# Banded attention by pairs of heads and halves of the queries, with alternately issued products

**Profiler page.** The page is one execution under the profiler, slowest core; times in us unless marked ns, Lnnn a source line. Parts: engine busy times, 40 slices in busy tenths (PEclk is TensorE's granted clock), DMA queues, the critical chain, the costliest instruction groups (busy, mean ns, idle before and its releaser), DMA issues. The chain is left out here.

```text
span 3086.4 us, 66249 instructions
## 1 busy us (share of the span) xinstructions
PE 3031.7 (98%) x25756; PEld 2962.7 (96%) x25756; DVE 2095.9 (68%) x3612; ACT 1582.3 (51%) x2760; POOL 605.3 (20%) x327
## 2 busy tenths in 40 slices
PE   9899999999999999999999999999999899999998
PEld 9799999999999799999999999999998799999898
DVE  4669788789996659888778886333255555555654
ACT  5364577655555654577655554222145354454443
POOL 1126377600001016477500000000020000000100
PEclk9999999999999999999999999999999899999999
DMA  5256655688896256655689994223242246565464
GB/s 189 81 162 186 183 164 163 197 260 288 288 370 204 88 158 194 191 164 162 191 286 317 312 318 148 90 95 93 91 117 76 73 148 194 171 192 176 144 196 144
DMA packets 172777, 560.62 MB, mean 182 GB/s; under 512 B 22480, under 2 KB 31440, under 8 KB 172000
## 3 DMA queue, kind: packets, MB, share of 16 engines
q1 hardware_dynamic: 172640, 558.83, 56.3%
HBM read 557.71 MB, written 1.05 MB: 181 GB/s over the span
## 5 line engine op out<-in xcount | busy, mean ns | idle before, releaser
L262 ACT ACTIVATE peer_e_hi<-raw 128x1024 fp32r<-128x1024 f32 x560 | 590.5, 1055 | 313.6 <-PE peer_e_out L1558 256.3
L266 DVE TENSOR_TENSOR ffn_lo<-raw,ffn_hi 128x1024 fp32r<-128x1024 f32 x256 | 312.9, 1225 | 470.8 <-ACT ffn_hi L262 470.8
L262 ACT ACTIVATE ffn_hi<-raw 128x1024 fp32r<-128x1024 f32 x264 | 279.2, 1061 | 531.5 <-PE ffn_acc L2843 337.4
L266 POOL TENSOR_TENSOR peer_e_lo<-raw,peer_e_hi 128x1024 fp32r<-128x1024 f32 x198 | 478.0, 2416 | 286.2 <-ACT peer_e_hi L262 285.6
L266 DVE TENSOR_TENSOR peer_e_lo<-raw,peer_e_hi 128x1024 fp32r<-128x1024 f32 x362 | 444.3, 1227 | 119.6 <-ACT peer_e_hi L262 115.8
L1554 PE MATMUL peer_e_out<-x_normed,peer_e_hi 128*128 128x256 f32 x2048 | 493.6, 283 | 0.0
L1555 PE MATMUL peer_e_out<-x_normed,peer_e_hi 128*128 128x256 f32 x2048 | 481.7, 278 | 0.0
L1624 PE MATMUL peer_e_out<-peer_h_pair,peer_e_hi 128*128 128x256 f32 x2048 | 477.7, 276 | 0.4 <-DVE peer_e_lo L266 0.4
L1625 PE MATMUL peer_e_out<-peer_h_pair,peer_e_hi 128*128 128x256 f32 x2048 | 477.5, 276 | 0.0
L1555 PEld LDWEIGHTS peer_e_out<-x_normed,peer_e_hi 128*128 128x128 f32 x2048 | 385.8, 188 | 0.0
L1554 PEld LDWEIGHTS peer_e_out<-x_normed,peer_e_hi 128*128 128x128 f32 x2048 | 385.3, 188 | 0.2 <-issue 0.2
(11 more groups left out here) (640 smaller groups left out, 6136.7 us busy)
## 6 DMA issues: line engine op xcount, KB each, us to landing
raw<-in_l_down SPq DMA_DIRECT2D x256, 512.0 KB, 3.6
raw<-in_l_up SPq DMA_DIRECT2D x256, 512.0 KB, 4.8
raw<-in_ffn_wi SPq DMA_DIRECT2D x176, 512.0 KB, 3.7
peer_e_ring<-in_w_mod SPq DMA_DIRECT2D x144, 512.0 KB, 5.3
raw<-in_ffn_wo SPq DMA_DIRECT2D x88, 512.0 KB, 3.6
raw<-in_l_peer_w_query SPq DMA_DIRECT2D x32, 512.0 KB, 3.5
raw<-in_w_in SPq DMA_DIRECT2D x26, 512.0 KB, 4.2
l_in_raw<-in_l_w_in SPq DMA_DIRECT2D x24, 512.0 KB, 4.4
```

What stands on the lines that cost most here:

```text
L262: return act.activation(hi, v, ACT.Copy)
L266: return eng.tensor_tensor(lo, v, hi.bitcast(F32), ALU.subtract)
```

**Old kernel.**

- time, median of 3 runs: 3085.26 us (3084.18 to 3092.69)
- profiled execution, its own time: 3088.12 us
- its span: 3086.4 us
- TensorE matmul busy: 3031.7 us (98%)
- VectorE busy: 2095.9 us (68%)
- ScalarE busy: 1582.3 us (51%)
- mean granted TensorE clock: 0.982
- first scores of the attention, last store begins: 2368.77 us, 2417.46 us
- first matmul of the stage after it: 2418.21 us

**Reference program.**

```python
A_HEADS_2, A_KV_HEADS, A_HEAD_DIM, WINDOW = 8, 2, 64, 128
...
    s_band = jnp.einsum('bnigrd,bnjgd->bgrnij', qb, kb).astype(jnp.float32) * scale
    s_ctx = jnp.einsum('bnigrd,blgd->bgrnil', qb, kc).astype(jnp.float32) * scale
...
    valid = (kpos >= 0) & (kpos < T) & (jnp.abs(kpos - qpos) <= WINDOW)
    s_band = jnp.where(valid, s_band, -jnp.inf)
    sink_l = jnp.broadcast_to(sink.astype(jnp.float32).reshape(1, G, R, 1, 1), s_band.shape[:-1] + (1,))
    p = jax.nn.softmax(jnp.concatenate([s_band, s_ctx, sink_l], axis=-1), axis=-1)
...
    o = (jnp.einsum('bgrnij,bnjgd->bnigrd', p[..., :nk].astype(vb.dtype), vb)
         + jnp.einsum('bgrnil,blgd->bnigrd', p[..., nk:nk + L].astype(vc.dtype), vc))
```

**Change tried.** A step j now takes two heads, 2p and 2p + 1, at one half of the queries. The two heads' matmuls are issued alternately: the scores in halves of 256 keys, the value products chunk by chunk, and the spreading of the inverse sums one after the other; the two heads lie in different rows or in different columns of TensorE. The store covers 128 rows by 128 queries, where it was 64 rows by 256. Both of a step's units now wait together, and the scores of step j + 1 stand ahead of the transpositions of step j - 1, where one of the two units stood behind them. The sinks of both heads come from one row, negated once ahead of the loop. Only the banded attention passes `less_sinks`; the other attention keeps its order. Lines without code are left out of the diff.

```diff
@@ -2063,19 +2063,23 @@
-    def __init__(self, qk, v, out, scale, sink=None):
-        self.qk, self.v, self.out, self.scale, self.sink = qk, v, out, scale, sink
-def attend(nc, K, name, heads, chunks_of, mask, beside):
-    units = [(h, t) for h in heads for t in range(TT)]
+    def __init__(self, qk, v, out, scale, sink=None, home=None):
+        self.qk, self.v, self.out, self.scale, self.sink, self.home = qk, v, out, scale, sink, home
+def attend(nc, K, name, heads, chunks_of, mask, beside, less_sinks=None):
+    pairs = less_sinks is not None
+    if pairs:
+        units = [(h, t) for p in range(0, len(heads), 2) for t in range(TT) for h in heads[p:p + 2]]
+    else:
+        units = [(h, t) for h in heads for t in range(TT)]
     J = len(heads)
     S_RING = 3
     with stage(nc, K.stages, name) as st:
@@ -2093,6 +2097,7 @@
         t_ps = st.ps("t", [P, 2, 512])
         o_ps = st.ps("o", [P, 2, 512])
         r_ps = st.ps("r", [P, 512])
+        sinks = st.sb("sinks", [P, J]) if pairs else None
         beside = beside(st)
         block = st.ctx.enter_context(nc.Block())
@@ -2101,6 +2106,11 @@
         def rows(h):
             return slice(base(h), base(h) + h.out.shape[0])
+        def both(j):
+            at = slice(j % TT * P, (j % TT + 1) * P)
+            return units[2 * j][0].home[:, at], at
         def of(j):
@@ -2124,6 +2134,20 @@
                     mm = pe.matmul(s_ps[:, n % S_RING, 0:widths[t]], q[:, t * P:(t + 1) * P], k[:, 0:widths[t]],
                                    start=i == 0, stop=i == len(h.qk) - 1)
                 mm.then_inc(scored, 1)
+            def score_both(j):
+                for n in (2 * j, 2 * j + 1):
+                    if n >= S_RING:
+                        pe.wait_ge(masked, n - S_RING + 1)
+                half = widths[j % TT] // 2
+                for at in range(0, 2 * half, half):
+                    for n in (2 * j, 2 * j + 1):
+                        h, t = units[n]
+                        q, k = h.qk[0]
+                        mm = pe.matmul(s_ps[:, n % S_RING, at:at + half], q[:, t * P:(t + 1) * P], k[:, at:at + half],
+                                       start=True, stop=True, skip_group_check=True)
+                mm.then_inc(scored, 2)
             def turn(n):
                 pe.wait_ge(exped, n // TT + 1)
@@ -2145,6 +2169,44 @@
                                    start=c == cs[0], stop=c == cs[-1])
                 mm.then_inc(product, 1)
+            def combine_both(j):
+                pe.wait_ge(copied, 2 * j + 2)
+                if j >= 2:
+                    pe.wait_ge(stored, j - 1)
+                cs = chunks_of[j % TT]
+                for c in cs:
+                    for n in (2 * j, 2 * j + 1):
+                        h = units[n][0]
+                        mm = pe.matmul(o_ps[rows(h), j % 2, 0:P], h.v(c), pt[:, n % 2, c],
+                                       start=c == cs[0], stop=c == cs[-1], skip_group_check=True)
+                mm.then_inc(product, 2)
+            def spread_both(j):
+                rec = of(j)[6]
+                pe.wait_ge(inverted, j + 1)
+                if j:
+                    pe.wait_ge(laid, j)
+                for i in range(2):
+                    h = units[2 * j + i][0]
+                    mm = pe.matmul(r_ps[rows(h), 0:P], rec[:, i:i + 1].to_broadcast([P, h.out.shape[0]]), K.ident[:],
+                                   start=True, stop=True, skip_group_check=True)
+                mm.then_inc(spread, 1)
+            def steps_by_pairs():
+                score_both(0)
+                for j in range(J + 2):
+                    if j + 1 < J:
+                        score_both(j + 1)
+                    if 1 <= j <= J:
+                        turn(2 * j - 2)
+                        turn(2 * j - 1)
+                        spread_both(j - 1)
+                        combine_both(j - 1)
+                    beside.tensor(pe, j)
             def spread_inverse(j):
                 h, rec = heads[j], of(j)[6]
                 pe.wait_ge(inverted, j + 1)
@@ -2155,6 +2217,9 @@
                                    rec[:, t:t + 1].to_broadcast([P, h.out.shape[0]]), K.ident[:], start=True, stop=True)
                 mm.then_inc(spread, 1)
+            if pairs:
+                steps_by_pairs()
+                return
             score(0)
             score(1)
             for j in range(J + 2):
@@ -2185,15 +2250,21 @@
                     dve.wait_ge(shifted, j - 1)
                 dve.tensor_tensor_reduce(m[:, n % 4, 0:widths[t]], s_ps[:, n % S_RING, 0:widths[t]],
                                          mask[:, t, 0:widths[t]], h.scale, LOWEST, ALU.add, ALU.max,
-                                         of(j)[0][:, t:t + 1]).then_inc(masked, 1)
+                                         of(j)[0][:, n % 2:n % 2 + 1]).then_inc(masked, 1)
             def shift(j):
                 sink = heads[j].sink
                 top, less, sink_at = of(j)[:3]
+                if pairs:
+                    first = 2 * (j // TT)
                 dve.wait_ge(masked, 2 * j + 2)
                 if j >= 2:
                     dve.wait_ge(exped, j - 1)
-                if sink is None:
+                if pairs:
+                    chain(dve.scalar_tensor_tensor(out=less, in0=top, scalar=-1.0, in1=sinks[:, first:first + 2],
+                                                   op0=ALU.mult, op1=ALU.min))
+                    dve.tensor_tensor(sink_at, less, less_sinks[:, first:first + 2], ALU.add).then_inc(shifted, 1)
+                elif sink is None:
                     dve.tensor_scalar(less, top, -1.0, None, ALU.mult).then_inc(shifted, 1)
                 else:
                     chain(dve.tensor_scalar(less, top, sink, -1.0, ALU.max, ALU.mult))
@@ -2214,9 +2285,16 @@
                 h = heads[j]
                 dve.wait_ge(product, 2 * j + 2)
                 dve.wait_ge(laid, j + 1)
+                if pairs:
+                    out, at = both(j)
+                    dve.tensor_tensor(out, o_ps[:, j % 2, 0:P], spread_rows[:, j % 2, 0:P], ALU.mult)\
+                        .then_inc(stored, 1)
+                    return
                 dve.tensor_tensor(h.out, o_ps[rows(h), j % 2, 0:T], spread_rows[rows(h), j % 2], ALU.mult)\
                     .then_inc(stored, 1)
+            if pairs:
+                chain(dve.tensor_scalar(sinks[:], less_sinks, -1.0, None, ALU.mult))
             for j in range(J + 2):
                 if j < J:
                     fuse(2 * j)
@@ -2235,9 +2313,10 @@
                 act.wait_ge(shifted, j + 1)
                 if j >= 2:
                     act.wait_ge(inverted, j - 1)
-                for t in range(TT):
-                    p = m[:, (2 * j + t) % 4, 0:widths[t]]
-                    ins = act.activation(p, p, ACT.Exp, bias=less[:, t:t + 1], accum_out=sums[:, t:t + 1])
+                for i in range(2):
+                    n = 2 * j + i
+                    p = m[:, n % 4, 0:widths[units[n][1]]]
+                    ins = act.activation(p, p, ACT.Exp, bias=less[:, i:i + 1], accum_out=sums[:, i:i + 1])
                 if heads[j].sink is not None:
                     ins = act.activation(sink_e, sink_at, ACT.Exp)
                 ins.then_inc(exped, 1)
@@ -2255,7 +2334,10 @@
                 act.wait_ge(spread, j + 1)
                 if j >= 2:
                     act.wait_ge(stored, j - 1)
-                act.activation(spread_rows[at, j % 2], r_ps[at, 0:T], ACT.Copy).then_inc(laid, 1)
+                if pairs:
+                    act.activation(spread_rows[:, j % 2, 0:P], r_ps[:, 0:P], ACT.Copy).then_inc(laid, 1)
+                else:
+                    act.activation(spread_rows[at, j % 2], r_ps[at, 0:T], ACT.Copy).then_inc(laid, 1)
             for j in range(J + 2):
                 if j < J:
@@ -3087,8 +3169,8 @@
                     return kv[:, c // TT, c % TT, 128 + g * WD:128 + (g + 1) * WD]
                 heads.append(Head([(qt[at:at + WD, i // 2], kt[at:at + WD, g])], v, mix[at:at + WD, i // 2],
-                                  WD ** -0.5, K.row("sink_2")[:, i:i + 1]))
-            attend(nc, K, "window", heads, [[0, 1, 2, 3]] * 2, mask, flow)
+                                  WD ** -0.5, K.row("sink_2")[:, i:i + 1], mix[:, i // 2]))
+            attend(nc, K, "window", heads, [[0, 1, 2, 3]] * 2, mask, flow, K.row("sink_2"))
             gla(nc, K, flow, gv, gr, mix, out)
         project_residual(nc, K, "wg_out", out, mix, following, HEADS_FIRST)
```

**Forecast.** TensorE bounds the attention, then VectorE: 4.0 us plus 0.7 of waits, a 4.7 us step. Winning 0.7 us in 8 steps (5.6) and 0.4 at the end gives 3085.3 - 6 = 3079.3 us, range 3073 to 3087.

**After the run.** The kernel needs nearly the same time, 0.47% less.

| | before | after |
|---|---|---|
| median time | 3084.72 us (3069.21 to 3101.34, 20 runs) | 3069.35 us (3052.84 to 3079.44, 20 runs) |
| ratio, with its 95% interval | | 0.9953 (0.9935 to 0.9971) |
| profiled execution, span | 3088.12 us, 3086.4 us | 3071.87 us, 3070.1 us |
| attention, first score to first matmul of the next stage | 2368.77 to 2418.21: 49.44 us | 2354.56 to 2394.62: 40.06 us |
| from the start to the attention | 2368.8 us | 2354.6 us |

By the ratio the kernel is faster by 0.47%, 14.5 us of 3084.7, with an interval from 8.9 to 20.1 us; the two medians themselves are 15.4 us apart. In the two traces the attention itself is shorter by 9.4 us.

The account below looks back on a forecast made before the run.

Parts of the forecast that it names:

- That TensorE bound the attention: Attention before the change: TensorE was said to be busy in all 5.46 us of a step.
- The forecast of 3.4 us of TensorE work for a step: Attention step: TensorE's work was to fall from 5.46 to about 3.4 us.
- That alternating two heads would halve scores and value products: Attention step: narrow matmuls issued alternately run side by side, so scores and value products take about half.
- a step of 4.7 us: Attention after the change: estimated step, down from 5.46 us, 0.7 us won in each of 8 steps.
- 4.0 us of VectorE work: Attention step: VectorE becomes the bound at 4.0 us, from 4.1 us and a store 0.2 us cheaper.
- 0.7 us of waits: Attention step: VectorE's estimated waits, in fixed order, for scores and for products behind exponentials and copies.
- the cheaper store: Attention step: the store was to get 0.2 us cheaper.
- 0.4 us from the last products: End of the attention: some 0.4 us won from the last products after the last exponentials.
- The way to slower: Attention: gappier TensorE held at clock 0.50, step 6.8 us, four such steps bring 3090 us; slower by over 0.3%: 0.06.

**Why the prediction was too cautious.**

**The main cause.** The attention got 9.4 us shorter (49.4 to 40.1 us), for the most part because the products of two heads, which lie in different rows or in different columns of TensorE, now stand next to each other and run side by side. A step is the attention of one head at both halves of the queries, or now of two heads at one half. TensorE had been busy in all of a step of 5.46 us; now it has gaps in a step of 3.9 to 4.3 us. Four steps at full clock give 5.7 of the 9.4 us. With one small matmul between the two heads' products such a step took 6.61 us, with the same matmul ahead of them 5.04 us (the attention 62.1 and 44.5 us, a part of that from a slower clock), and the scores of one head took as long alone (1.06 us) as those of both heads together (1.07 us). A further 3.3 us is what a slow clock had cost the old first step; no run ties its absence to the change.

**That TensorE bound the attention: right.** Before, it was busy for 21.82 of 21.82 us in four steps. The forecast of 3.4 us of TensorE work for a step came to 3.55 us.

**That alternating two heads would halve scores and value products: right in size, wrong in what does it.** Scores went from 2.1 to 1.06 us a step and value products from 1.84 to 1.03. But alternation matters for the value products alone: with both put head by head, the scores still took 1.07 us, the value products 1.52, and the attention 41.1 us instead of 40.1. It is the pairing that lets the heads overlap; the alternate issue adds 1.0 us to it, or 2.0 us counted over the first five steps, ahead of the changed kernel's slow stretch. The Trainium skill, in "TensorEngine Tiling (Array Packing)", section "Theoretical Speedup", gives up to 2 times where the small dimension is at most 64. The trace agrees: the scores became 2.0 times as fast (2.1 to 1.06 us) and the value products 1.8 times (1.84 to 1.03).

**The step that failed: a step of 4.7 us, made of 4.0 us of VectorE work and 0.7 us of waits.** Measured over four steps at full clock, it was 4.02 us. Both terms were too large. VectorE's work was 3.55 us (14.20 us in four steps), and all else was 0.47. Only the cheaper store had been counted, at 0.2 us (it went from 0.42 to 0.29); the two small operations of `shift` also went from 0.23 us each (most often) to 0.16, and over the whole attention VectorE's work fell by 0.41 us a step (34.39 to 31.13 us). The waits were sized by no row at all. And VectorE did not become the only bound: in two of the four steps, of 3.92 us, TensorE's own 3.55 us and 0.37 us of waiting for ScalarE's copies of its transpositions make up the step; in the other two that wait was 0.42 and 0.72 us, because ScalarE had waited for VectorE and came late to the copies. With both products issued head by head, which adds 0.49 us to the value products, each of four steps took 4.41 us, 0.49 more than 3.92. At 1.4 us won in a step instead of 0.7, four steps gave 5.7 us by themselves. The terms of the forecast, 4.1 less 0.2 and 0.7, make 4.6 us and not 4.7, which does not change this.

**A term left out: the slow clock of the old first step.** The kernel before spent 2376 to 2382 us at a granted clock of 0.50, and its first step took 8.72 us instead of 5.46, 3.3 us more. The forecast used that row only as a danger to the changed kernel. In the changed kernel the first step took 4.55 us at full clock. With ten matmuls put into TensorE's gaps in the kernel before, the clock held 1.00 and the first step took 6.55 us, of which the added matmuls were 1.09: the same 5.46. So 3.3 us of the 9.4 are a slow clock that did not come again, and that may be luck: of six profiled kernels of the new order, which differ only in the order of issue or in small matmuls, three had a clock of 0.50 to 0.78 around the first step and three had 1.00. The changed kernel has its own slow stretch, at 2388 to 2392, where its last full step takes 5.62 us; with both products head by head, at full clock, that step took 4.73. Of the forecast 0.4 us from the last products next to nothing came (4.20 us before, 4.18 after, from the last transpositions to the next stage), and the last two steps gave 0.2 us.

**The way to slower, the clock held at half in most steps: did not come.** The four steps from 2365 to 2381 ran at 1.00, although TensorE had gaps of 0.4 to 0.7 us in each. The slow stretch at the end came behind a longer gap (0.28 of 2 us busy at 2386), but with both products head by head the clock stayed at 1.00 behind one just as long (0.24 of 2 us at 2402).

**The rest of the difference.** The forecast was 6 us, the attention gave 9.4, and the kernel's time 14.5 us (8.9 to 20.1). No run ties the last 5 us to the change. The instructions ahead of the attention are the same in all kernels, and still the attention began at 2368.8 and 2346.3 us in two profiles of the old order (the second with the gap filled), and at 2343.5 to 2368.5 us in six of the pairwise order; behind the attention came 668.2 and 671.6 us with the old order, and 668.4 to 685.3 with the new. A gain of 9.4 us is a ratio of 0.9970, inside the measured interval of 0.9935 to 0.9971, though at its edge. So the median of 3069.35 us lies below the range of 3073 to 3087 us for two reasons: a centre 3.4 us too high in the attention, and too little room for a program whose own runs spread over 27 to 32 us. The first alone would not have done it: with 9.4 us in place of 6 the forecast is 3075.9 us, inside the range.

**What to carry to other kernels.**

Where products use half of TensorE's rows or columns, put the products of two such halves next to each other, ahead of any matmul that uses the whole array; this halved their time here. Alternate them: eight value records a head (two for each float32 matmul) took 1.03 us alternated and 1.52 head by head, while four score records a head overlapped as well head by head. Whether their number, their length or the kind of half makes that difference was not told apart. When a stage that TensorE bounds gets its work halved, add up the next engine's work of one step afresh with the changed operations, and set beside it the halved work plus the wait inside the old engine's own loop, read from a row (here 3.55 and 0.37 us). Price any step that ran at half clock before by itself, as a gain that may or may not come.

**What the runs showed of the hardware.**

Order of issue and order of execution are not the same thing for disjoint parts of TensorE. Four score records of one head followed by four of the other took 1.07 us, no more than alternated (1.06), and records of both were in flight in the first 0.1 us. With eight value records a head the overlap was partial: 1.52 us, where full overlap takes 1.03 and, each head alone, eight take 1.02, 2.04 in all. There the second head's records began 0.49 us behind the first head's, when five of the first head's eight had begun. What sets this was not measured by itself.

One small matmul over the whole array between the two heads ends the overlap. It took 0.31 us from its start to the start of the next matmuls (2376.65 to 2376.96), and a step was 1.57 us longer than with the same matmul ahead of both heads.

The granted clock is not fixed by how busy TensorE is just before. The kernel with only the value products head by head ran parts of its attention at 0.50 and took 43.0 us, the one with the scores head by head as well held 1.00 and took 41.1, with steps of 4.41 us in both. The clock fell to 0.50 behind a gap on TensorE in the kernel before (0.63 of 2 us busy at 2372), and stayed at 1.00 behind one in the changed kernel (0.57 of 2 us at 2358). Over 20 runs of the changed kernel its mean lay between 0.978 and 0.986.
